# A gated attention and convolution block on one core: 1024 columns of the query projection as a seventh group of half-size products

**Profile.** How to read it: one execution, slowest core, us unless ns; L and a number is a source line. 1 busy time by engine, 2 the same in 40 slices (tenths; PEclk the granted TensorE clock), 3 DMA queues, 4 the chain that set the end, 5 groups by cost and what they waited for, 6 DMA issues and landing times.

```text
span 1199.7 us, 18087 instructions
## 1 busy us (share of the span) xinstructions
PE 1188.8 (99%) x7228; PEld 1064.9 (89%) x7228; DVE 961.5 (80%) x1172; ACT 675.7 (56%) x887; POOL 28.4 (2%) x50
## 2 busy tenths in 40 slices
PE   8999999999999999999999999999999999999997
PEld 8998898898988989889888899999999999888886
DVE  6988988989989989899865557777777778788654
ACT  7566656656656656656555445445544554676443
POOL 1000000000000000000000010000000000000000
PEclk9999999999999999999999999999999999999999
DMA  6787887897888888888677666688767867997683
GB/s 216 247 296 270 281 288 265 291 300 256 295 283 285 278 288 290 270 302 277 194 234 256 217 213 224 213 255 254 211 208 261 253 214 242 350 312 256 202 279 116
DMA packets 188739, 307.16 MB, mean 256 GB/s; under 512 B 9872, under 2 KB 128736, under 8 KB 187232
## 3 DMA queue, kind: packets, MB, share of 16 engines
q1 hardware_dynamic: 179248, 290.23, 73.1%
q10 hardware_dynamic: 9408, 15.78, 4.4%
HBM read 287.34 MB, written 18.63 MB: 255 GB/s over the span
## 4 chain that ended last, share of the span: by engine, by line
PE 98%; issue 1%; DMA 1%; ACT 0%; DVE 0%; ACTq 0%; POOLq 0%; POOL 0%
PE ps L1726 24%; PE ps L1728 24%; PE ps L1727 24%; PE ps L1742 8%; PE ps L1741 7%; PE ps L1743 4%; PE ps L1740 3%; DMA chan_rows<-in_norm_gain 1%; PE ps L1751 0%; PE ps L1775 0%; PE ps L1907 0%; PE ps L1926 0%; PE ps L1720 0%; PE ps L1878 0%; PE ps L1882 0%
## 5 line engine op out<-in xcount | busy, mean ns | idle before, releaser
L1090 DVE TENSOR_TENSOR w_lo<-w_raw,w_hi 128x1024 fp32r<-128x1024 f32 x188 | 232.4, 1243 | 109.2 <-ACT w_hi L754 109.0
L754 ACT CAST w_hi<-w_raw 128x1024 fp32r<-128x1024 f32 x190 | 198.6, 1050 | 183.4 <-PE ps L1728 119.0
L1726 PE MATMUL ps<-h,w_hi 128*128 128x258 f32 (+1 forms) x1024 | 293.5, 287 | 0.1
L1727 PE MATMUL ps<-h,w_hi 128*128 128x258 f32 (+1 forms) x1024 | 291.4, 285 | 0.0
L1728 PE MATMUL ps<-h,w_lo 128*128 128x258 f32 (+1 forms) x1024 | 291.1, 284 | 0.0
L1726 PEld LDWEIGHTS ps<-h,w_hi 128*128 128x128 f32 x1024 | 192.9, 188 | 2.7 <-issue 0.5
L1727 PEld LDWEIGHTS ps<-h,w_hi 128*128 128x128 f32 x1024 | 193.0, 188 | 2.4
L1728 PEld LDWEIGHTS ps<-h,w_lo 128*128 128x128 f32 x1024 | 192.9, 188 | 0.0
L1208 DVE TENSOR_TENSOR w_lo<-w_raw,w_hi 128x1024 fp32r<-128x1024 f32 x122 | 148.3, 1220 | 20.8 <-ACT w_hi L810 20.7
L1742 PE MATMUL ps<-h,w_hi 128*128 128x512 f32 x408 | 159.7, 397 | 0.0
L810 ACT CAST w_hi<-w_raw 128x1024 fp32r<-128x1024 f32 x122 | 127.1, 1050 | 30.7 <-PE ps L1728 27.4
(11 more groups left out here) (244 smaller groups left out, 2158.8 us busy)
## 6 DMA issues: line engine op xcount, KB each, us to landing
w_raw<-in_w_in SPq DMA_DIRECT2D x226, 512.0 KB, 5.1
quads<-in_w_in SPq DMA_DIRECT2D x144, 512.0 KB, 4.4
w_raw<-in_w_conv_o SPq DMA_DIRECT2D x32, 512.0 KB, 4.8
w_raw<-in_w_out SPq DMA_DIRECT2D x30, 512.0 KB, 5.1
quads<-in_w_in SPq DMA_DIRECT2D x48, 256.0 KB, 4.3
w_raw<-in_w_att_o SPq DMA_DIRECT2D x19, 512.0 KB, 6.0
t_quads<-in_w_att_o SPq DMA_DIRECT2D x8, 1024.0 KB, 5.8
t_dram<-t_quads SPq DMA_DIRECT2D x8, 1024.0 KB, 9.3
```

Source lines behind the costliest of these rows:

```text
L754: nc.scalar.copy(w_hi[:, hi_slot(c), :], raw_unit(c)).then_inc(w_rounded, 1)
L1090: nc.vector.tensor_tensor(w_lo[:, lo_slot(c), :], raw_unit(c), w_hi[:, hi_slot(c), :].bitcast(F32), ALU.subtract).then_inc(w_split, 1)
L1726: nc.tensor.matmul(dst, a_hi, b_hi, start=start, stop=False, skip_group_check=resumed)
L1727: nc.tensor.matmul(dst, a_hi, b_lo, start=False, stop=False, skip_group_check=resumed)
```

**Starting point.**

- time, median of 3: 1201.72 us
- profiled execution, own time: 1201.61 us
- its span: 1199.7 us
- granted clock of TensorE, mean: 0.997
- TensorE matmul busy: 1188.8 us (99%)
- TensorE weight load busy: 1064.9 us (89%)
- VectorE busy: 961.5 us (80%)
- ScalarE busy: 675.7 us (56%)
- HBM: 287.34 MB read, 18.63 MB written, 255 GB/s over the span
- chain of work that ended last: TensorE 98%, issue 1%, DMA 1%

**Reference program.**

```python
D_MODEL, SEQ, N_META, ATT_HEADS = 2048, 256, 16, 16      # float32 throughout

def hybrid_layer(x, norm_g, w_in, b_f, conv_w, w_att_o, w_conv_o, w_out):
    h = rmsnorm(x, norm_g)
    proj = h @ w_in                                      # all projections are one product, split by columns
    q, k, v, f_logit, z_att, u, gate_b, gate_c, z_conv, m_att, m_conv = split(proj)
    log_f = log_sigmoid(f_logit + b_f)
    o_att = forgetting_attention(heads(q), heads(k), heads(v), log_f)   # softmax(q k^T / sqrt(128) + D), causal
    y_att = (o_att * silu(z_att)) @ w_att_o
    o_conv = gate_b * short_conv(gate_c * u, conv_w)
    y_conv = (o_conv * silu(z_conv)) @ w_conv_o
    merged = sigmoid(m_att) * y_att + sigmoid(m_conv) * y_conv
    return x + merged @ w_out
# 16 meta tokens stand before the 256 real ones; only real tokens are returned, after a last rmsnorm
```

**Change tried.** A seventh group is hosted in the convolution stage. It computes columns 0 to 1023 of q, and stores them in a fourth plane of the DRAM buffer. For that the groups span 16 convolution units instead of 18, and every one of them is followed by a step. In the attention stage pairs 0 to 3 no longer have q units (8 units instead of 12): their q is loaded from DRAM, turned by four TensorE transposes and rounded. At the boundaries between groups the first step waits for each bank by itself (P1 for the copy of P1, P5 for C12, P2 for C21), and the first A step does its P5 product before its P2 product. ScalarE's copies and VectorE's chain C12, V, C21, C22 stand earlier in their engines' order, ahead of the rounding and splitting of the hosted step. Pairs 0 to 3 of attention use other PSUM banks in turn, and the sums of the attention's output weights are made in other places of a pair (units 1 and 4 instead of 7 and 11). The diff, cut to its core:

```diff
@@ -63,15 +63,15 @@
 RAW, RING, LEAD = 4, 8, 5
 UK = 4
 PER = KT // UK
-N_CONV, N_F, N_ATT, N_OUT = 4 * PER, 2, 3 * PER, 2 * KT
+N_CONV, N_F, N_OUT = 4 * PER, 2, 2 * KT
 CONV_UNITS = N_CONV * PAIRS
 
 
-GROUPS, GROUP_COLS = 6, 1024
+GROUPS, GROUP_COLS = 7, 1024
 GROUP_UNITS = (CONV_UNITS - N_CONV) // GROUPS
 STEPS = KT // 2
 A_AFTER = (0, 1, 2, 3, 4, 5, 6, 7)
-B_AFTER = (9, 10, 11, 12, 13, 14, 15, 16)
+B_AFTER = (8, 9, 10, 11, 12, 13, 14, 15)
 STEP_AFTER = A_AFTER + B_AFTER
 GROUP_SLOTS = GROUP_UNITS + 2 * len(STEP_AFTER)
 CONV_RING, QUADS = 5, 3
@@ -120,7 +120,26 @@
 U_F = CONV_UNITS + HOSTED
 U_WC = U_F + N_F
 U_ATT = U_WC + N_BRANCH
-U_WA = U_ATT + N_ATT * PAIRS
+Q_HOSTED = PAIRS // 2
+PROJECTIONS = 3
+K_OF, Q_OF, V_OF = range(PROJECTIONS)
+
+
+def att_kinds(i):
+
+    return (K_OF, V_OF) if i < Q_HOSTED else (K_OF, Q_OF, V_OF)
+
+
+def n_att(i):
+    return PER * len(att_kinds(i))
+
+
+def att_first(i):
+    return sum(n_att(before) for before in range(i))
+
+
+N_ATT = att_first(PAIRS)
+U_WA = U_ATT + N_ATT
 U_OUT = U_WA + N_WA
 UNITS = U_OUT + N_OUT
 
...
@@ -335,7 +371,7 @@
     p5 = place("p", "p5", [P, HALF])
     sum_t1 = nc.alloc_sbuf_tensor_at("sum_t1", [P, 2, STEPS, P], F32, offset=o_at + KT * SEQ * 2)
     sum_t0 = nc.alloc_sbuf_tensor_at("sum_t0", [P, 2, STEPS, P], F32, offset=o_at + KT * SEQ * 6)
-    gates = nc.dram_tensor("gates_dram", (3, SEQ, D), F32, kind="Internal").ap()
+    gates = nc.dram_tensor("gates_dram", (4, SEQ, D), F32, kind="Internal").ap()
     t_dram = nc.dram_tensor("t_dram", (STEPS, P, 4, HALF), F32, kind="Internal").ap()
     os_dram = nc.dram_tensor("os_dram", (PAIRS - 1, P, 4 * P), F32, kind="Internal").ap()
 
...
@@ -653,7 +695,7 @@
                     before = divmod(s - QUADS, len(STEP_AFTER))
                     sp.wait_ge(w_split, RAW + step_slot(*before) + 2)
                 q, k = quad(g, step), 2 * (step % STEPS)
-                col = (COL_MC, COL_MA, COL_Z)[g // 2] + g % 2 * GROUP_COLS
+                col = (COL_MC, COL_MA, COL_Z, COL_Q)[g // 2] + g % 2 * GROUP_COLS
                 sp.dma_start(quads[:, q, 0, :], w_in_k[:, k, col:col + GROUP_COLS]).then_inc(quad_landed[q], 16)
                 width = HALF if step < STEPS else GROUP_COLS
                 sp.dma_start(quads[:, q, 1, 0:width], w_in_k[:, k + 1, col:col + width]
...
@@ -844,6 +886,21 @@
                     round_conv(n)
                 else:
                     round_unit(None, 0, conv_slot(n))
+                g = group_at(n, A_AFTER[-1] + 2)
+                if g is not None:
+                    if g > 0:
+                        act.wait_ge(gate_stored[C21], g * 16)
+                        act.wait_ge(c22_made, g)
+                    act.wait_ge(w_used, RING + step_slot(g, STEPS - 1) + 1)
+                    nc.scalar.copy(stage[0][:], ps[:, P1_BANK, :]).then_inc(p1_kept, 1)
+                    act.wait_ge(w_used, RING + step_slot(g, STEPS - 1) + 2)
+                    nc.scalar.copy(p5[:], ps[:, P5_BANK, :]).then_inc(p5_kept, 1)
+                g = group_at(n, B_AFTER[-1] + 2)
+                if g is not None:
+                    if g > 0:
...
@@ -976,8 +1018,24 @@
                     act.wait_ge(att_step, (i + 1) * ATT_STEPS)
                     nc.scalar.copy(o[:, HI, i * 2:i * 2 + 2, :], prod2[:]).then_inc(o_rounded, 1)
 
+            def load_q(i):
+
+                if i > 0:
+                    act.wait_ge(q_turned, i)
+                if i > 1:
+                    act.wait_ge(att_step, (i - 1) * ATT_STEPS)
+                act.dma_start(q_nat[:], gates[3].rearrange("(t p) n -> p t n", p=P)[:, :, i * 2 * P:(i + 1) * 2 * P]
+                              ).then_inc(q_landed, 16)
+
+            act.wait_ge(conv_sig, PAIRS)
+            load_q(0)
             for i in range(PAIRS):
-                for j in range(1, N_ATT + 1):
+                hosted = i < Q_HOSTED
+                units = n_att(i)
+                first = U_ATT + att_first(i)
+                for j in range(1, units + 1):
+                    if j == 7 and i + 1 < Q_HOSTED:
+                        load_q(i + 1)
                     if j == 2:
 
...
@@ -986,13 +1044,16 @@
                     if i > 0:
                         finish_pair(i - 1, j)
                     if j == PER:
-                        act.wait_ge(w_used, RING + U_ATT + i * N_ATT + j)
+                        act.wait_ge(w_used, RING + first + j)
                         bank = att_bank(i, K_OF)
                         nc.scalar.copy(k_hi[:], ps[:, bank:bank + 2, 0:TOK]).then_inc(kq_rounded, 1)
-                    if j == 2 * PER:
+                    if j == 3 and hosted:
+                        act.wait_ge(q_turned, i + 1)
+                        nc.scalar.copy(q_hi[:], q_turned_ps(i)).then_inc(kq_rounded, 1)
+                    if j == 2 * PER and not hosted:
                         act.wait_ge(free[att_bank(i, Q_OF)], att_free(i, Q_OF) + 1)
                         nc.scalar.copy(q_hi[:], joined[:]).then_inc(kq_rounded, 1)
-                    if j == 11:
+                    if j == units - 1:
 
                         act.wait_ge(att_step, i * ATT_STEPS + 2)
                         for b in range(2):
...
@@ -1304,6 +1365,29 @@
                     split_conv(n)
                 else:
                     split_unit(None, 0, conv_slot(n))
+                g = group_at(n, A_AFTER[-1] + 2)
+                if g is not None:
+                    dve.wait_ge(p1_kept, g + 1)
+                    nc.vector.tensor_tensor(stage[0][:], stage[0][:], ps[:, P2_BANK, :], ALU.add
+                                            ).then_inc(c11_made, 1)
+                g = group_at(n, B_AFTER[-1] + 2)
+                if g is not None:
+                    dve.wait_ge(u2_kept, g + 1)
+                    dve.wait_ge(w_used, RING + step_slot(g, 2 * STEPS - 1) + 2)
+                    if g > 0:
+                        dve.wait_ge(gate_stored[C12], g * 16)
+                    nc.vector.tensor_tensor(stage[1][:], stage[2][:], ps[:, P5_BANK, :], ALU.add
+                                            ).then_inc(c12_made, 1)
+                    dve.wait_ge(c12_made, g + 1)
+                    nc.vector.tensor_tensor(stage[2][:], stage[2][:], ps[:, P7_BANK, :], ALU.add
+                                            ).then_inc(v_made, 1)
+                    dve.wait_ge(v_made, g + 1)
+                    dve.wait_ge(gate_stored[C11], (g + 1) * 16)
+                    nc.vector.tensor_tensor(stage[0][:], stage[2][:], ps[:, P2_BANK, :], ALU.subtract
+                                            ).then_inc(c21_made, 1)
+                    dve.wait_ge(c21_made, g + 1)
...
                     if i > 0:
                         finish_pair(i - 1, j)
-                    if j == 7:
+                    if j == t_loops(i)[0]:
                         sum_t(i, 0)
                         sum_t(i, 1)
-                    if j == (11 if i < PAIRS - 1 else 7):
+                    if j == t_loops(i)[1]:
                         sum_t(i, 2)
                         sum_t(i, 3)
+                    if j == 3 and hosted:
+                        bank = att_bank(i, Q_OF)
+                        dve.wait_ge(kq_rounded, 2 * i + 1)
+                        nc.vector.tensor_tensor(q_lo[:], q_turned_ps(i), q_hi[:].bitcast(F32), ALU.subtract
+                                                ).then_inc(free[bank], 1)
                     if j == PER:
 
...
                         bank = att_bank(i, K_OF)
-                        dve.wait_ge(kq_rounded, 2 * i + 1)
+                        dve.wait_ge(kq_rounded, 2 * i + (2 if hosted else 1))
                         nc.vector.tensor_tensor(k_lo[:], ps[:, bank:bank + 2, 0:TOK], k_hi[:].bitcast(F32),
                                                 ALU.subtract).then_inc(free[bank], 1)
-                    if j == 2 * PER:
+                    if j == 2 * PER and not hosted:
...
@@ -1809,9 +1879,17 @@
                 if step < STEPS:
                     if first:
                         pe.wait_ge(s_split, 1)
-                        if g > 0:
-                            pe.wait_ge(c21_made, g)
                     pe.wait_ge(w_split, RAW + c + 1)
+                    if first and g > 0:
+                        pe.wait_ge(u2_kept, g)
+                        product(p1, *h_piece(0, 2 * s), *one(left), start=first, stop=last_one)
+                        pe.wait_ge(w_split, RAW + c + 2)
+                        pe.wait_ge(c12_made, g)
+                        product(p5_, *sum_piece(S1, s), *two(left), start=first, stop=last_one)
+                        pe.wait_ge(c21_made, g)
+                        product(p2, *h_piece(0, 2 * s + 1), *one(right), start=first, stop=last_one
+                                ).then_inc(w_used, 2)
+                        return
                     product(p1, *h_piece(0, 2 * s), *one(left), start=first, stop=last_one)
```

(108 more changed lines are left out.)

39 lines of the change are left out of this document (13 added, 26 removed).

**Predicted.** TensorE was taken to bound the kernel throughout: -44.7 us of q products, +38.5 for a group, +1.5 for transposes, together -4.7, gave 1197.0 us without waits. With small waits, 1197.7 us was predicted, range 1195.5 to 1204.

**After the run.** Change in run time: +0.21%.

The changed kernel takes 1204.63 us (median of 9 runs, 1203.99 to 1207.05), beside 1202.65 us of the kernel before on the same chips: ratio 1.0021, 95% interval 1.0011 to 1.0031. It is slower by about 2 us; a gain of 4.0 us was forecast (1197.7 against 1201.72). The profiled execution took 1204.09 us, 2.5 us more than that of before.

The account below looks back on a forecast made before the run.

Parts of the forecast that it names:

- TensorE's work: Whole kernel: TensorE bounds it, so its change in work counts first; sum -4.7 us, 1197.0 us if it never waits.
- 44.7 us of q products gone: Attention, four pairs: 16 q units of 8 blocks removed, 128 pairs of products at 0.349 us each.
- 38.5 us for a group: Hosted stretch: one added group has 168 matmuls of 512 columns at 0.229 us each.
- 1.5 us for the turned q: Attention: sixteen added TensorE transposes of q, at most 2.4 us, likelier 1.5.
- about fully loaded: B half of each hosted group, which has the weight sums: VectorE has about no time to spare; no us given.
- off its lead: B half of each hosted group: VectorE lives on the lead it has over TensorE; no wait priced.
- a few tenths per boundary at most: Boundaries between groups: expected TensorE waits, with the P2 product about 4.2 us after the last B step.
- some 2 us earlier: Group boundary: the chain stands two splits earlier in the new order, gaining some 2 us on C21, before at 3.9 us.
- Attention has room: Attention: VectorE busy only 52.68 of 70 us, and the hosted pairs also drop four splits and a join.
- The load of about 97%: Hosted stretch: VectorE's busy share of a new group of 83.3 us, after losing two convolution units.
- The other side: Hosted B halves: VectorE's lead runs out, TensorE stalls 1.5 us in each of seven groups, 1207.5 us; slower had chance 0.20.

**Why the prediction was wrong.**

**The main cause.** The change took away the convolution units without a hosted step, in which VectorE had regained its lead over TensorE: one between a group's halves, one after each group and four after the last. VectorE's busy share over 400 us of the hosted stretch rose from 92 to 94%, and TensorE now waits for it in every group and right behind the stretch. The loss is 4.9 us: 2.35 us within the hosted stretch, 2.5 us in the forget gate and the convolution's output projection. With VectorE's sums of weights cut to 8 of 512 columns (its busy time 60.4 instead of 74.6 of 80 us, more DMA traffic per time, not less) the hosted stretch was 3.4 us shorter; with the last group's chain C12, V, C21, C22 cut in the same way as well, and q loaded early, the kernel took 1197.35 us instead of 1204.63. The new packing with the old six groups and no q among them made the hosted stretch 2.07 us longer (1203.96 us beside 1202.56). That run had the new order at the boundaries too, so how much of it is the missing units and how much the order is not shown.

**TensorE's work: right.** The sum was 44.7 us of q products gone, 38.5 us for a group, 1.5 us for the turned q, together -4.7 us. With the weight sums left out, so that TensorE no longer waited there, the hosted stretch was 580.67 - 543.24 = 37.4 us longer than before. The kernel before had waits of its own there, which are gone in that kernel: at 197 and 287 us a B half's first product waited for C11, 0.43 and 0.45 us lost, and with smaller gaps they make about 1.1 us, which brings the group to 38.5. Attention shrank by 41.9 us with q loaded early and both VectorE terms taken away; 0.9 us of waiting were left in it, so the work shrank by 42.8 us where 43.2 were forecast.

**The step that failed: the waits behind this work.** Between the sum, 1197.0 us, and the forecast, 1197.7 us, the prediction left 0.7 us for all waits of TensorE. It had VectorE "about fully loaded" in the B half and living "off its lead", and looked for waits at the boundaries between groups alone, "a few tenths per boundary at most". Measured against the kernel before, the waits cost 2.35 us in the hosted stretch, 2.5 us behind it and 1.9 us at the first hosted q. They stand in four places:

1. *The B half, 7 x 0.34 us.* Priced at nothing. Behind the sixth B step VectorE's lead is used up, and the next unit's split comes late, in every group.
2. *The boundary, 6 x 0.14 us.* A wait was named there, and its size was right. But the reason given for it to be small was wrong: C21 was to be ready some 2 us earlier than the 3.9 us after the last B step of before, since the chain stands two splits earlier. It was ready at 4.2 us (147.14 to 151.36), because VectorE came late to the chain; with the weight sums cut it was ready at 3.25 us, and no gap was left.
3. *The end of the stretch, 2.5 us.* It was not looked at, and two waits stand there. The first, 1.2 us, is the chain C12, V, C21, C22, 2.9 us long on VectorE, which now stands directly ahead of the first split of output weights: cut to 8 columns, it gave back 1.1 us. The second, 1.3 us, is the missing lead: it stayed with the chain cut (it even grew to 2.0) and went, but for 0.2, with the weight sums. By the chain of waits it reaches TensorE by a detour: late splits, a late load of 6.49 us, late casts, and then the forget gate's small operations on both engines before the next split. That path is read from one trace; no run took the load out of it.
4. *The first hosted q, 1.9 us.* "Attention has room" was right for VectorE's load, and the later pairs run as forecast. But the load of the first q from DRAM was issued at 748.57 us, 3.5 us into attention, and TensorE needed it 2.5 us later:

```profile
750.91 0.28 PE L1798 MATMUL ps<-h,w_lo 128*128 128x272 f32 x1
752.90 0.66 PE L2036 MATMUL ps<-ident,q_nat 128*128 128x128 f32 x4 [1.70 <-DMA q_nat<-gates_dram]
```

Asked for earlier, it still left 0.9 us for the bank it is turned into, which VectorE empties last in the output projection. About 1.0 us of the 1.9 belongs to the load, the rest to the bank.

The first two places make 3.2 of the 3.4 us (584.09 - 580.67) that the seven groups lose against the kernel without the weight sums. The load of about 97% reckoned for a whole group was too high (measured: 94% over 400 us), and still TensorE waits: what counts is the half with the sums, where VectorE is busy 97% of the time.

**The other side was named, with the right mechanism.** It said that VectorE's lead runs out in each B half, at 1.5 us a group and 1207.5 us in all. The measured size is 0.5 us a group, and with the two places that were not in it the kernel came to 1204.6. That this is near is in part luck, since more than half of the loss lay in those two places.

In us, the changed kernel against the one before: -4.7 for the work, +2.35 waits in the hosted stretch, +2.5 behind it, +2.2 in attention (1.9 for the first q), +0.25 at the start of the kernel, which varies between executions: +2.6, as the profiled executions show.

**What to carry to other kernels.**

Where a second engine runs close behind the one that bounds the kernel (here busy 92% of the time before, 94% after), units without extra work are not waste: they are where it regains its lead, and their removal has to be priced by the half of the loop with the most work, and at the stage that follows the loop. Give the first use of a new DRAM round trip a look of its own: the load, and the bank it lands in, since its steady uses tell nothing about it. Measure stages by the starts of their first instructions; a busy share of 99% and the matmuls' rows in a list of waits can both hide several us.

**What the runs showed of the hardware.**

A wait of TensorE for q of 1.95 us (with the last chain cut to 8 columns) or 2.01 us (with the weight sums cut) was followed by a granted clock of 0.66 and 0.76 over the next whole 5 us windows, a pitch of 0.23 instead of 0.12 us, and some 1.6 us lost (27.16 us to the second turning of q became 28.72 and 28.73), almost as much as the wait; after the 1.70 us of the changed kernel the clock stayed at 1.00. The Trainium skill, page "TensorE: Matmul & The Clock Gate", Part 1, says that the clock falls to 1.2 GHz after idleness and comes back with sustained work. By that, the trace agrees in kind, with 0.66 beside it.

Gaps of TensorE shorter than the part of a matmul that overlaps the next hardly show as idle time of its matmuls: the pitch before 304.11 us was 0.24 us too long, of which 0.08 lie beyond the drawn end of the matmul before, and 3.2 us of such gaps in the hosted stretch left TensorE at 79.9 of 80 us in each window. The rows of the weight loads show more of them (7 waits of 0.5 us and 6 of 0.3).

A matmul of 512 columns that had waited took 0.33 or 0.34 us to the next start instead of 0.23 (at 304.11 and 151.41 us), so a short wait cost about 0.1 us more than itself.
